# A two-scalar softmax normalization and a moved high-part cast in a fused two-block transformer kernel

**Trace summary.** The page is one execution under the profiler, slowest core; times in us unless marked ns, Lnnn a source line. Parts: engine busy times, 40 slices in busy tenths (PEclk is TensorE's granted clock), DMA queues, the critical chain, the costliest instruction groups (busy, mean ns, idle before and its releaser), DMA issues.

```text
span 2230.0 us, 37876 instructions
## 1 busy us (share of the span) xinstructions
PE 2191.7 (98%) x15228; PEld 1961.8 (88%) x15228; DVE 1783.8 (80%) x3504; ACT 1165.2 (52%) x2044; POOL 0.2 (0%) x4
## 2 busy tenths in 40 slices
PE   7999999999999999999999999999999999999998
PEld 7888889898889988997988987898888889979998
DVE  7889978689887898888898866577877876478898
ACT  4776556565544655458655544444212136476543
POOL 0000000000000000000000000000000000000000
PEclk9999999999999999999999999999999999999999
DMA  7326665466565566651666532014554523334663
GB/s 251 138 77 236 221 209 191 165 217 236 196 201 188 204 235 197 225 197 39 225 235 197 174 114 76 7 70 160 170 173 158 170 80 104 138 106 152 213 233 121
DMA packets 70158, 373.57 MB, mean 168 GB/s; under 512 B 7392, under 2 KB 16736, under 8 KB 37984
## 3 DMA queue, kind: packets, MB, share of 16 engines
q1 hardware_dynamic: 61472, 361.52, 47.4%
q10 hardware_dynamic: 8512, 9.63, 1.4%
HBM read 369.03 MB, written 1.05 MB: 166 GB/s over the span
## 4 chain that ended last, share of the span: by engine, by line
PE 89%; DVE 7%; ACT 2%; DMA 1%; issue 1%; DVEq 0%; ACTq 0%
PE ps L498 86%; DVE w_lo L2065 1%; DVE hid_f L2453 1%; PE ps L842 1%; DVE hid_f L2475 1%; PE ps L779 1%; DMA w_raw<-weights 1%; PE ps L826 1%; ACT w_hi L1387 0%; DVE X L2196 0%; PE ps L767 0%; DVE X L2343 0%; DVE a_both L2065 0%; ACT p_ring L1525 0%; DMA sm<-small 0%
## 5 line engine op out<-in xcount | busy, mean ns | idle before, releaser
L498 PE MATMUL ps<-a_both,w_hi 128*128 128x256 f32 (+1 forms) x4864 | 1057.0, 328 | 14.6 <-DVE a_both L2127 10.6
L498 PEld LDWEIGHTS ps<-a_both,w_hi 128*128 128x128 f32 x4864 | 808.1, 190 | 88.0 <-issue 13.0
L2065 DVE TENSOR_TENSOR w_lo<-w_raw,w_hi 128x1024 fp32r<-128x1024 f32 (+1 forms) x632 | 708.5, 1148 | 97.0 <-ACT w_hi L1387 79.2
L498 PE MATMUL ps<-a_both,w_lo 128*128 128x256 f32 (+1 forms) x3136 | 714.6, 292 | 0.0
L1387 ACT CAST w_hi<-w_raw 128x1024 fp32r<-128x1024 f32 (+2 forms) x436 | 402.9, 973 | 330.3 <-DMA w_raw<-weights 329.1
L498 PEld LDWEIGHTS ps<-a_both,w_lo 128*128 128x128 f32 x3136 | 521.3, 191 | 24.1
L498 PE MATMUL ps<-hid_both,w_hi 128*128 128x512 f32 (+2 forms) x2216 | 527.9, 348 | 1.1 <-DVE w_lo L2065 0.6
L498 PEld LDWEIGHTS ps<-hid_both,w_hi 128*128 128x128 f32 x2216 | 382.0, 189 | 53.9 <-issue 5.7
L498 PE MATMUL ps<-hid_both,w_lo 128*128 128x256 f32 (+2 forms) x1460 | 340.5, 305 | 0.0
L498 PEld LDWEIGHTS ps<-hid_both,w_lo 128*128 128x128 f32 x1460 | 236.5, 190 | 16.9
L1393 ACT CAST w_hi<-w_raw 128x1024 fp32r<-128x1024 f32 (+1 forms) x196 | 200.9, 1025 | 1.7 <-DMA w_raw<-weights 1.3
(11 more groups left out here) (235 smaller groups left out, 1895.8 us busy)
## 6 DMA issues: line engine op xcount, KB each, us to landing
w_raw<-weights SPq DMA_DIRECT2D x250, 1024.0 KB, 4.8
pe_sb<-weights SPq DMA_DIRECT2D x96, 512.0 KB, 5.6
w_raw<-weights SPq DMA_DIRECT2D x64, 704.0 KB, 4.0
pe_sb<-na_bias ACTq DMA_DIRECT2D x32, 128.0 KB, 2.2
X<-x_t SPq DMA_DIRECT2D x2, 512.0 KB, 7.1
X<-c_rows ACTq DMA_DIRECT2D x2, 512.0 KB, 4.2
qk<-qk ACTq DMA_DIRECT2D x4, 256.0 KB, 6.8
qk<-ctx_t ACTq DMA_DIRECT2D x1, 1024.0 KB, 5.9
```

The costliest lines, as they stand in the source:

```text
L498: return nc.tensor.matmul(out, stationary, moving, start=start, stop=stop)
L2065: return v.tensor_tensor(out, a, b.bitcast(F32), ALU.subtract)
```

**Starting point.**

| | us |
|---|---|
| time, median of three runs | 2231.95 |
| span of the profiled execution (no separate time is recorded for it) | 2230.0 |
| PE busy, whole span | 2191.7 (98%) |
| DVE busy, whole span | 1783.8 (80%) |
| ACT busy, whole span | 1165.2 (52%) |
| first NSA attention, 101 to 131 us: PE busy | 26.71 of 30 |
| the same stretch: DVE busy | 29.18 of 30 |
| the same stretch: ACT busy | 29.91 of 30 |

**Reference program.**

```python
def masked_softmax(s, mask):
    s = jnp.where(mask, s.astype(jnp.float32), -jnp.inf)
    m = jnp.max(s, axis=-1, keepdims=True)
    e = jnp.where(mask, jnp.exp(s - m), 0.0)
    d = jnp.sum(e, axis=-1, keepdims=True)
    return e / jnp.where(d > 0, d, 1.0)
...
gates = jax.nn.sigmoid(gates).reshape(B_, S_, 3, G, R)
...
o = (gates[:, :, 0, :, :, None] * o_cmp + gates[:, :, 1, :, :, None] * o_slc
     + gates[:, :, 2, :, :, None] * o_win)
return o.reshape(B_, S_, NSA_HEADS * dh) @ w_out
```

**Patch.** For gated items, the multiplication of the four reciprocals by the gates is dropped; each of the four scalings of the probabilities then takes the reciprocal as its first scalar and the gate as its second. In the two NSA layers the high part of a finished tile is cast by DVE in its step i (item i-4, between the scores of item i and the scaling of item i-1) and not by ACT. The other attentions keep ACT's cast.

```diff
@@ ScalarE
-            def pair_attention(name, beside=None, behind=None, load_bias=None):
+            def pair_attention(name, beside=None, behind=None, load_bias=None, cast_outputs=True):
...
-                    if 0 <= b and items[b]["last"]:
+                    if cast_outputs and 0 <= b and items[b]["last"]:
                         pair_high(name, b, PAIR_O)
...
-                pair_attention(f"nsa{j}", beside, behind)
+                pair_attention(f"nsa{j}", beside, behind, cast_outputs=False)
@@ VectorE
                 step(v.reciprocal(recip[:, b % 4, 0:w], sums[:, b % 4, 0:w]))
-                if g is not None:
-                    sync()
-                    both = recip[:, b % 4, :].rearrange("p (e r) -> p e r", e=2)
-                    step(v.tensor_tensor(both, both, gate[:, :, g:g + REP + 1:REP].rearrange("p r e -> p e r"), ALU.mult))
                 sync()
                 for e in range(2):
                     for r, (c, _) in enumerate(rows):
                         at = p_pair(name, b)[:, e * W + c.start:e * W + c.stop]
                         x = len(rows) * e + r
-                        last = v.tensor_scalar(at, at, recip[:, b % 4, x:x + 1], None, ALU.mult)
+                        r_col = recip[:, b % 4, x:x + 1]
+                        if g is None:
+                            last = v.tensor_scalar(at, at, r_col, None, ALU.mult)
+                        else:
+                            q = g + REP * e
+                            last = v.tensor_scalar(at, at, r_col, gate[:, r, q:q + 1], ALU.mult, ALU.mult)
                 last.then_inc(a["p_ready"], 1)
+
+            def pair_high(name, b, banks):
+
+                dve.wait_ge(att[name]["pv_done"], b + 1)
+                t = ITEMS[name][b]["tile"]
+                v.tensor_copy(a_hi[:, t, LAT], ps[:, banks[t % 2], 0:S]).then_inc(att[name]["o_hi"], 1)
...
-            def pair_attention(name, out_unit, beside=None, bias=False, begun=0):
+            def pair_attention(name, out_unit, beside=None, bias=False, begun=0, cast_outputs=False):
...
                         pair_reduce(name, i, PAIR_S[i % 2], bias)
+                    b = i - 4
+                    if cast_outputs and 0 <= b and items[b]["last"]:
+                        pair_high(name, b, PAIR_O)
                     if 0 <= i - 1 < N and (begun or i != 2):
...
-                pair_attention(f"nsa{j}", u + 2, beside, begun=1)
+                pair_attention(f"nsa{j}", u + 2, beside, begun=1, cast_outputs=True)
```

**Estimate beforehand.** The prediction took VectorE to bound both NSA loops: 2.1 us in the body and 0.9 us at the end make 3.0 us a loop, so 2231.95 + 6.0 = 2238.0 us, range 2234.0 to 2240.5 us.

**Effect.** Change in run time: +0.31%.

| | before | after |
|---|---|---|
| median, us | 2232.10 | 2238.49 |
| lowest to highest of 8 runs each, us | 2231.66 to 2237.41 | 2236.86 to 2243.81 |
| ratio after / before, 95% interval | | 1.0031 [1.0021, 1.0041] |
| profiled execution: own time; span, us | not recorded; 2230.0 | 2239.05; 2237.3 |
| length of the first / second NSA loop, us | 46.36 / 46.35 | 48.94 / 48.94 |

The change makes the kernel about 0.3% slower. The length of a loop is taken here from TensorE's first turn of the compressed branch's probabilities (96.67 us before, 98.44 us after in the first loop) to VectorE's first addition of the output projection to `X` (143.03 and 147.38 us). The first loop is 2.58 us longer and the second 2.59 us, 5.2 us for both.

The account below looks back on a forecast made before the run.

Parts of the forecast that it names:

- VectorE bounds the loop and ScalarE's freed time buys nothing: Both NSA loops: VectorE sets 5.30 us a tile; taking ScalarE's cast away shortens nothing by itself.
- The second scalar costs 60 ns a scaling and outweighs the dropped multiplication: Scalings, per item: four second scalars add 0.24 us, the dropped multiplication saves 0.20 us; about 0.04 us lost.
- the second read hides behind the instruction before it: Scalings: each item saves 0.20 us, paying for the loop's casts; about 2232.3 us; within 0.2% had chance 0.30.
- The cast takes as long as the low part and waits for nothing: VectorE's new cast in the NSA loops: 0.33 us a tile, like the low part, with no wait.
- The body of a loop: Up to a loop's last scores: five casts (1.65 us) and some eleven scalings (0.45 us), 2.1 us.
- The end of a loop: Two more casts around the weight split bring the last low part later, another 0.9 us a loop.
- The sum: Both NSA loops: 3.0 us a loop, 6.0 us for two, giving 2238.0 us.

**Why the prediction was right.**

The main cause of the slowdown, from 2232.1 to 2238.5 us (ratio 1.0031, 95% interval 1.0021 to 1.0041), is that the cast of the finished tiles was moved onto VectorE, the engine whose own work sets the length of the two attention loops. With the cast moved alone a loop was 2.07 us longer than before; with the whole change it was 2.59 us longer, with the two-scalar scaling alone 0.33 us. The dropped multiplication would have paid for the cast, but reading the second scalar in every scaling took back what it gave.

- **VectorE bounds the loop and ScalarE's freed time buys nothing: right.** Through the body of the loop the chain of waits still runs through VectorE alone after the change, and ScalarE, rid of its cast, waits for TensorE's turned probabilities eight times between 101 and 130 us, where the trace before lists no wait. A tile of two items takes 5.63 us against 5.30. The reason given, that ScalarE waited for VectorE's evicted scores, no row shows: before the change it was busy for 29.91 of 30 us, and the only slack in its timeline is about 0.13 us a tile, ahead of a copy of turned probabilities (the copy at 115.85 us starts 0.23 us after the instruction before it, the one at 113.27 us 0.10 us). No run took the cast from ScalarE without giving it to VectorE.
- **The second scalar costs 60 ns a scaling and outweighs the dropped multiplication: right.** The kernel before already held the price: an operation of the same shape took 347 ns with one scalar from memory and 407 ns with two, and the new scaling takes 407 ns. Dropping the multiplication gave 0.20 us an item, four second scalars took 0.24 us. With two scalars and ScalarE's cast the kernel measured a ratio of 1.0000 (0.9991 to 1.0009), each loop 0.33 us longer. That the second read hides behind the instruction before it, the way in which the time would have stayed at about 2232.3 us, did not happen: four scalings in a row hold VectorE for 1.25 us, against 1.01 us with one scalar. That way was priced rightly, though: with a constant in place of the gate, and the cast still on VectorE, the kernel measured a ratio of 1.0000 (0.9991 to 1.0009), with loops 0.18 and 0.14 us shorter than before.
- **The cast takes as long as the low part and waits for nothing: right.** 0.34 us of the chain, with no idle time before it.
- **The body of a loop, forecast at 2.1 us: mis-sized, 1.7 us.** With the last two casts given back to ScalarE a loop was 1.68 and 1.67 us longer than before; that is the body. The term was five casts of 0.33 us plus eleven items at 0.04 us, all added to a tile of 5.30 us, which would make 5.71 us a tile; it measured 5.63. The tile of 5.30 us was not all work: once a tile VectorE waited about 0.09 us for TensorE's scores. These lines are of the timelines before and after the change (start us, us, engine, line, operation): TensorE's turn of the item that VectorE has just scaled (L826) and the scores that TensorE makes next (L498), VectorE's low part (L2065) and the eviction of those scores (L2453).

```profile
109.91 0.59 PE L826 MATMUL ps<-sm,hid_f 64*128 64x64 f32 x12 [0.61 <-DVE hid_f L2475]
111.66 0.93 PE L498 MATMUL ps<-qk 64*128 64x128 f32 x8
112.22 0.42 DVE L2065 TENSOR_TENSOR a_both<-ps,a_both 128x256 fp32r<-128x256 f32 x1
112.64 0.29 DVE L2453 CUSTOM_DVE_ANT_0 hid_f<-ps,sm 128x128 f32<-128x128 f32 x1
```

```profile
112.08 0.59 PE L826 MATMUL ps<-sm,hid_f 64*128 64x64 f32 x12 [0.57 <-DVE hid_f L2476]
113.83 0.93 PE L498 MATMUL ps<-qk 64*128 64x128 f32 x8
114.75 0.42 DVE L2065 TENSOR_TENSOR a_both<-ps,a_both 128x256 fp32r<-128x256 f32 x1
115.09 0.28 DVE L2453 CUSTOM_DVE_ANT_0 hid_f<-ps,sm 128x128 f32<-128x128 f32 x1
```

  Before the change the scores end at 112.59 us and their eviction starts 0.05 us later, 0.42 us after the low part began; after the change the scores end at 114.76 us, well ahead, and 0.34 us lie between the two. The busy time hides the wait, since the low part's recorded end fills the gap. So the first 0.09 us of what the change adds between that turn and the eviction cost nothing. The cast lies there, and with the cast alone a tile took 5.54 us, which is 5.30 + 0.33 - 0.09. Time added ahead of the turn is not hidden, because the scores come 1.75 us after the turn in both kernels and move with it. With the two-scalar scaling alone this showed: of the 0.08 us that it adds to a tile's two items, one item's 0.04 us lies ahead of the turn and was paid, and a tile took 5.35 us.
- **The end of a loop, forecast at 0.9 us: right.** Giving the last two of the eight casts back to ScalarE shortened a loop by 0.90 and 0.92 us and took away TensorE's stall of 0.68 us. What came late there was not made up.
- **The sum: close.** 3.0 us a loop was forecast and 2.59 measured, 5.2 us for two; the forecast time of 2238.0 us lies 0.5 us from the median of 2238.5. The difference of the medians, 6.4 us, is more than the two loops explain; the lowest times before and after, 2231.66 and 2236.86 us, lie 5.2 us apart. At least one of the runs after, the profiled one, lost 1.5 us to a lower TensorE clock ahead of the first loop, and the three longest, 2240.57 to 2243.81 us, had a mean granted clock of 0.995 or 0.996 where the others had 0.998. So the closeness of the total is partly luck: the two loops were forecast 0.8 us too long, and time lost outside them, at least part of it to the clock, made up for it. What each of the other runs lost in this way was not traced.

**What to carry to other kernels.**

When several engines share a loop, look at which one the chain of waits never leaves; work moved onto it is paid for, less only the waits that it fills (with the cast alone, a tile took 0.24 us more, not 0.33), even if the engine it came from looks just as busy. An operation saved there has to be priced by rows of the new form, not by its instruction count. Fusing two small operations is no gain if what the fused form costs more, over all its uses, exceeds the operation dropped: here four times 60 ns against 200 ns. At a loop's end check separately what else stands in the same queue: two casts of 0.34 us cost 0.9 us there because they stood between a weight split and a result that TensorE was waiting for.

**What the runs showed of the hardware.**

A scalar operand from memory has a price of its own on VectorE. For a 128x256 scaling in SBUF, one scalar from memory took 347 ns with or without a constant second factor, and two took 407 ns; for 128x128 it was 284 and 344 ns. It is 60 ns for either size. The Trainium skill, page "VectorE: DVE Perf Modes", section "Scalar operands", states that a scalar operand is either a constant or one value read per partition; both kinds stand in these rows.

In SBUF the scaling is fast per column: from 128 to 256 columns it grew by 347 - 284 = 63 ns, about 0.5 ns a column. Reading from PSUM was slower; these are groups of the kernel before, a cast from SBUF (`t_ring`) and two copies from PSUM (`ps`) (busy us, mean ns | idle and releaser).

```profile
L3048 DVE CAST hid_both<-t_ring 128x256 fp32r<-128x256 f32 x24 | 7.1, 294 | 0.8
...
L3120 DVE COPY qk<-ps 128x512 f32<-128x512 f32 x8 | 5.5, 688 | 6.5 <-PE ps L498 6.5
...
L3120 DVE COPY qk<-ps 128x256 f32<-128x256 f32 x8 | 3.0, 416 | 0.0
```

The copies make 688 - 416 = 272 ns for 256 columns, about 1.06 ns a column. The cast of 256 columns took 294 ns from SBUF; the moved cast, of the same shape but from PSUM, took 419 ns, as long as the subtraction beside it. The Trainium skill, page "VectorE: DVE Perf Modes", section "Mode 2×_2P — use both read ports for one tensor", says that a one-source fp32 operation runs two elements a cycle in SBUF and not from PSUM; these rows agree.

The granted clock of TensorE fell in two of the six profiled executions, although the engine had been busy for all 24.00 us of the stretch from 60 to 84 us, at a clock of 1.00. After the change it was 0.81 and 0.77 in the next two stretches of 4 us and 1.00 again from 92 us; with the cast alone it was 0.68, 0.50 and 0.54 in the next three and 1.00 again from 96 us. In the other four it stayed at 1.00 there. What made it fall no run here shows.
